# A hybrid decoder layer on eight cores: tanh gates and a new order in the attention stage, V scratch rows without ones, and the last output block closed by quarters

### What is the reference?

```python
DILATIONS = ((128, 1), (512, 4), (2048, 16))
def _branch_inputs(x, pos, norm_g, w_in, ln_g, ln_b):
    z = _rms_norm(x, norm_g) @ w_in
    q, k, v, ga, u, vc, gb = jnp.split(z, SPLITS, axis=-1)
    q = _rope(q.reshape(hs), pos); k = _rope(k.reshape(hs), pos); v = v.reshape(hs)
    u = jax.nn.gelu(u)
    vc = _layer_norm(jax.nn.gelu(vc), ln_g, ln_b)
    return q, k, v, ga, u, vc, gb
...
def _output(o_attn, ga, o_chunk, gb, x, w_out):
    a = o_attn.reshape(B, T, D_ATTN).astype(x.dtype) * jax.nn.silu(ga)
    c = o_chunk * jax.nn.silu(gb)
    return x + jnp.concatenate([a, c], axis=-1) @ w_out
...
    y_prompt = _rms_norm(xp, final_g)
    y_sample = _rms_norm(xs, final_g)
```

### Which lines change?

The gate becomes 0.5 z (1 + tanh(z/2)): one Tanh pass on ScalarE and two scalar-tensor products on VectorE instead of three passes and two products. Four gate tiles are computed among the last rope transposes, ahead of the attention, in the accumulator banks; 43 lie inside and one behind it, and the columns of group B come first. PV follows its scores by three units instead of two (four probability buffers). Sample attention takes two head pairs' worth of columns in one step: 16 steps for 32. The accumulator is closed without a copy: Ln reads the denominators and VectorE the numerators out of PSUM. The scratch rows hold no ones (128 columns for a head pair instead of 192); the ones are set once in SBUF beside the V rows, and the host swaps the two heads of a pair in the weights of V and back in the outputs. The output projection computes the group B half of blocks 0 and 1 first. The sample block is closed in quarters of 512 columns, with the gain multiplied in before the root is known, and the last scaling is shared by two engines.

```diff
 for _c in range(6):
-    GCOLS += [('a', _c), ('b', _c + 2)]
+    GCOLS += [('b', _c + 2), ('a', _c)]
 GCOLS += [('a', 6), ('a', 7)]
 GTILES = [(kind, c, t0, nt) for (kind, c) in GCOLS for (t0, nt) in TSPLIT]
 NG = len(GTILES)
-GPIECES = [(kind, 2 * q) for q in range(4) for kind in ('b', 'a')]
+BGATES = 1 + max(g for g, t in enumerate(GTILES) if t[0] == 'b')
+GPIECES = [('b', 0)] + [(kind, 2 * q + (2 if kind == 'b' else 0)) for q in range(3) for kind in ('b', 'a')] + [('a', 6)]
+LAG = 3
...
-    while roped:
-        ev.append(('F', ROPE_OF[roped.pop(0)]))
+    ev.append(('F', ROPE_OF[roped.pop(0)]))
+    ev += [('G', 0), ('G', 1), ('F', ROPE_OF[roped.pop(0)]), ('G', 2), ('G', 3)]
+    assert not roped
...
+NFIRST = 4
+NQS = 16
...
-    chunks = [(g, j) for g in range(NG - 3) for j in range(16)]
+    chunks = [(g, j) for g in range(NFIRST, NG - 1) for j in range(16)]
+    scored = [4 + 9 * n for n in range(NQS)]
+    share = [1.0 + (0.7 if u in scored else 0.0) + (3.8 if u % 20 == 3 and u > 20 else 0.0) for u in range(160)]
...
-        if ns < 32 and u >= 4 + 4.65 * ns and ns - np_ < 2:
+        if u in scored:
             ev.append(('SQ', ns))
-            if ns % 2 == 1 and ns // 2 + 2 < 16:
-                ev.append(('CK', ns // 2 + 2))
+            if ns + 2 < NQS:
...
+            if j == 0 and g >= NFIRST + 2 and gyu.get(g - 2, 160) > u:
+                break
...
-        if u >= 2:
-            ev.append(('PV', u - 2))
-        if np_ < ns and u >= su[np_] + 3 and 2 <= gpos % 16 <= 13 and gyu.get(gpos // 16 - 1, u) < u:
-            ev.append(('SP', np_, gpos // 16))
+        if u >= LAG:
+            ev.append(('PV', u - LAG))
+        if np_ < ns and u >= su[np_] + 3 and 2 <= gpos % 16 <= 13 and gyu.get(NFIRST + gpos // 16 - 1, u) < u and i not in (3, 4):
+            ev.append(('SP', np_, NFIRST + gpos // 16))
             np_ += 1
-            if np_ % 2 == 0 and np_ // 2 + 1 < 16:
-                ev.append(('CL', np_ // 2 + 1))
-            if np_ == 32:
+            if np_ + 1 < NQS:
...
-        if h >= 1 and i == 1:
+        if h >= 1 and i == LAG - 1:
             ev.append(('XC', h - 1))
-        if h >= 1 and i in (2, 3, 4):
-            ev.append(('FIN', h - 1, i - 2))
+        if h >= 1 and i in (4, 5):
+            ev.append(('FIN', h - 1, i - 4))
         if h >= 1 and i in (6, 7):
             ev.append(('FM', h - 1, i - 6))
-        if late and made and u >= late[0][0] + (3 if GTILES[late[0][1]][0] == 'a' else 0):
+        if h < 7 and i in (9, 11, 13, 15):
+            ev.append(('QZ', h + 1, (i - 9) // 2))
+        if late and made and u >= late[0][0] + (3 if GTILES[late[0][1]][0] == 'a' else 0) and late[0][1] < NG - 3:
...
-    ev += [('PV', 158), ('PV', 159), ('XC', 7)]
-    ev += [('GY', g) for _, g in late[made:]]
-    ev += [('GM', g) for _, g in late]
-    for g in range(NG - 3, NG):
-        ev += [('G', g, 0, 16), ('GE', g), ('GY', g)]
-        if g == NG - 3:
-            ev += [('FIN', 7, part) for part in range(3)] + [('FM', 7, e) for e in range(2)]
-    ev += [('GM', g) for g in range(NG - 3, NG)]
-    assert np_ == 32, np_
+    ev += [('PV', 160 - n) for n in range(LAG, 0, -1)]
+    g = NG - 1
+    ev += [('GY', q) for _, q in late[made:]]
+    ev += [('XC', 7), ('G', g, 0, 16)]
+    ev += [('FIN', 7, 0), ('GE', g), ('FIN', 7, 1), ('FM', 7, 0), ('GY', g), ('FM', 7, 1)]
+    ev += [('GM', q) for _, q in late] + [('GM', g)]
...
-    vscr = nc.dram_tensor("vscr", [3072, 8 * 192], BF16, kind="Internal").ap()
+    vscr = nc.dram_tensor("vscr", [3072, 8 * 128], BF16, kind="Internal").ap()
...
-        Vt = A.bf(37 * 192).rearrange("p (m c) -> p m c", m=37)
+        Vo = A.bf(37 * 192 + 64)
+        Vt = Vo[:, 64:].rearrange("p (m c) -> p m c", m=37)
         KTsP = A.bf(8 * 128).rearrange("p (h t) -> p h t", h=8)
         A.p = s3_mark
-        PTf = [A.bf(512) for _ in range(3)]
+        PTf = [A.bf(512) for _ in range(LAG + 1)]
         QZ = [A.bf(2 * 1024).rearrange("p (e t) -> p e t", e=2) for _ in range(2)]
-        rD = A.f32(1024)
+        PTs = [A.bf(144).rearrange("p (s m q) -> p s m q", s=2, m=9) for _ in range(2)]
...
-        XYc = [A.f32(1024) for _ in range(2)]
+        num, rD = A.f32(1024), A.f32(1024)
...
+            if g < NFIRST:
+                return ps[:, g * 512:g * 512 + GTILES[g][3]]
...
+                if ev[0] == 'G':
+                    g = ev[1]
+                    kind, c, t0, nt = GTILES[g]
+                    w, cs = gpiece(g)
+                    E.wait_ge(s_wg[w % 3], 16)
+                    E.wait_ge(s_mixd, 9)
+                    for j in range(16):
+                        ins = E.matmul(out=gbank(g), lhsT=WG[w % 3][:, j, cs:cs + 128], rhs=xnT[:, j, t0:t0 + nt], start=(j == 0), stop=(j == 15))
+                    ins.then_inc(s_g, 1)
...
+                    if u == 0:
+                        E.wait_ge(s_gf, NFIRST)
+                        E.wait_ge(s_v1, 2)
...
-                            ins = E.matmul(out=to, lhsT=Vt[:, vt, 64 * e:64 * e + 128], rhs=PTf[u % 3][:, pc].rearrange("p (r i) -> p r i", i=to.shape[2]), start=(u % 20 == 0 and n < 2), stop=False, skip_group_check=True)
+                            ins = E.matmul(out=to, lhsT=Vo[:, 192 * vt + 128 * (1 - e):192 * vt + 128 * (1 - e) + 128], rhs=PTf[u % (LAG + 1)][:, pc].rearrange("p (r i) -> p r i", i=to.shape[2]), start=(u % 20 == 0 and n < 2), stop=False, skip_group_check=True)
...
-                    for m in range(8):
-                        E.matmul(out=ps_sample(it)[:, m, :], lhsT=KTq[it // 2 % 2][:, it % 2, 128 * m:128 * m + 128], rhs=QsBD[:, b, hp, :], start=True, stop=True)
-                    E.matmul(out=ps_sample(it)[:, 8, :], lhsT=KTsP[:, hp, :], rhs=QsBD[:, b, hp, :], start=True, stop=True).then_inc(s_qk, 1)
+                    for sub in range(2):
+                        hp = it // 4 * 2 + sub
+                        for m in range(8):
+                            E.matmul(out=ps_sample(it)[:, sub, m, :], lhsT=KTq[it % 2][:, sub, 128 * m:128 * m + 128], rhs=QsBD[:, b, hp, :], start=True, stop=True)
+                        ins = E.matmul(out=ps_sample(it)[:, sub, 8, :], lhsT=KTsP[:, hp, :], rhs=QsBD[:, b, hp, :], start=True, stop=True)
+                    ins.then_inc(s_qk, 1)
...
+                    for sub in range(2):
+                        hp = it // 4 * 2 + sub
+                        o = pN[:, 8 * sub:8 * sub + 8]
+                        for m in range(8):
+                            E.matmul(out=o, lhsT=Vc[it % 2][:, m, 128 * sub:128 * sub + 128], rhs=PTs[s][:, sub, m, :], start=(m == 0), stop=False)
+                        E.matmul(out=o, lhsT=Vs[0:16, hp * 128:hp * 128 + 128], rhs=PTs[s][0:16, sub, 8, :], start=False, stop=True)
                     E.wait_ge(s_ssum, it + 1)
-                    E.matmul(out=pD, lhsT=onesf, rhs=PTsum[s][:, 0:8], start=True, stop=True).then_inc(s_spv, 1)
-
-            for b in range(9):
+                    E.matmul(out=pD, lhsT=onesf, rhs=PTsum[s], start=True, stop=True).then_inc(s_spv, 1)
+
+            for b, j0, j1 in [(0, 8, 16), (1, 8, 16), (0, 0, 8), (1, 0, 8)] + [(b, 8, 24) for b in range(2, 9)]:
...
-                if b == 0:
-                    E.wait_ge(s_xc, 8)
-                    E.wait_ge(s_yc, 8)
-                if b == 1:
+                if b == 0 and j0 == 8:
+                    E.wait_ge(s_xc, 16)
+                    E.wait_ge(s_yc, 16)
+                    E.wait_ge(s_gm, BGATES)
+                if b == 1 and j0 == 8:
                     E.wait_ge(s_exp, len(SLOTS))
                     E.wait_ge(s_gf, NG)
-                    E.wait_ge(s_sos, 32)
+                    E.wait_ge(s_sos, NQS)
+                if b == 0 and j0 == 0:
+                    E.wait_ge(s_gm, NG)
+                    E.wait_ge(s_fm, 16)
+                    E.wait_ge(s_sgm, 1)
...
-                parts = [(q, j) for q in range(4) for j in range(8, 16)] + [(q, j) for q in range(4) for j in range(8)]
-                if b >= 1:
-                    parts = [(q, j % 16) for q in range(4) for j in range(8, 24)]
-                for n, (q, j) in enumerate(parts):
-                    if b == 0 and q == 0:
-                        if j == 8:
-                            E.wait_ge(s_gm, NG)
-                            E.wait_ge(s_sgm, 1)
-                        if j == 0:
-                            E.wait_ge(s_fm, 32)
-                        E.wait_ge(s_wo[j], 32 if j in (15, 0, 1) else 16)
-                    lh = QTA[:, j, b * 128:b * 128 + nt] if j < 8 else CT[:, j - 8, b * 128:b * 128 + nt]
-                    rh = wo_rows(j)[q // 2][:, (q % 2) * 512:(q % 2 + 1) * 512]
-                    ins = E.matmul(out=po[0:nt, q * 512:(q + 1) * 512], lhsT=lh, rhs=rh, start=(j == 8), stop=(j == 7))
-                ins.then_inc(s_po, 1)
+                for q in range(4):
+                    for j in range(j0, j1):
+                        j = j % 16
+                        if b == 0 and q == 0:
```

(173 more changed lines are left out.)

127 lines of the change are left out of this document (53 added, 74 removed).

### Where does the old version spend its time?

How to read it: one execution, slowest core, us unless ns; L and a number is a source line. 1 busy time by engine, 2 the same in 40 slices (tenths; PEclk the granted TensorE clock), 3 DMA queues, 4 the chain that set the end, 5 groups by cost and what they waited for, 6 DMA issues and landing times.

```text
span 1103.0 us, 19397 instructions; the slowest of 8 cores (1081.6 to 1103.0 us)
## 1 busy us (share of the span) xinstructions
PE 952.3 (86%) x6320; PEld 517.7 (47%) x6320; DVE 538.5 (49%) x909; ACT 450.7 (41%) x791; POOL 224.1 (20%) x240
## 2 busy tenths in 40 slices
PE   1569998999999899988799987887788868799996
PEld 1235444455554444434465434564565546544442
DVE  2456303554665560168613766465665645513333
ACT  2344232345445223344312224675676647711111
POOL 1123201211243661032201530121221211100000
PEclk9989999999999999989999998898999979999998
DMA  9998012243244249900692954598999977534431
GB/s 216 191 217 175 30 51 87 92 151 110 104 145 150 83 81 217 185 3 1 103 173 42 120 65 83 96 171 152 168 175 160 175 150 134 116 133 170 151 119 48
DMA packets 105760, 137.68 MB, mean 125 GB/s; under 512 B 42416, under 2 KB 88752, under 8 KB 100240
## 3 DMA queue, kind: packets, MB, share of 16 engines
q0 software_dynamic: 45136, 55.62, 34.2%
q1 hardware_dynamic: 51248, 67.12, 20.6%
q10 hardware_dynamic: 9280, 13.70, 3.6%
HBM read 165.44 MB, written 26.54 MB: 174 GB/s over the span
## 4 chain that ended last, share of the span: by engine, by line
PE 63%; DMA 14%; DVE 8%; ACT 7%; issue 6%; ACTq 1%; POOL 0%; DVEq 0%; SPq 0%; POOLq 0%
PE ps L665 32%; PE ps L797 12%; PE ps L741 5%; DMA arena<-vscr 5%; DMA arena<-w_in 5%; PE ps L663 5%; PE ps L711 2%; PE ps L728 2%; ACT arena L897 2%; PE ps L649 2%; DMA vscr<-arena 1%; PE ps L675 1%; DVE arena L1002 1%; DMA arena<-b_s 1%; DVE arena L1102 1%
## 5 line engine op out<-in xcount | busy, mean ns | idle before, releaser
L665 PE MATMUL ps<-arena 128*128 128x512 bf16 (+1 forms) x2176 | 494.9, 385 | 29.7 <-DMA arena<-w_in 10.3
L665 PEld LDWEIGHTS ps<-arena 128*128 128x128 bf16 (+1 forms) x2176 | 209.9, 98 | 278.9 <-issue 48.6
L1195 POOL TENSOR_TENSOR arena<-arena 128x512 f32<-128x512 f32 (+1 forms) x68 | 101.3, 1489 | 309.6 <-ACT arena L839 307.9
L741 PE MATMUL ps<-arena 128*128 128x344 bf16 (+1 forms) x768 | 148.6, 323 | 1.2 <-DVE arena L1134 0.5
L797 PE MATMUL ps<-arena 128*128 128x512 bf16 (+1 forms) x576 | 127.1, 384 | 4.9 <-DVE arena L1138 4.9
L897 ACT ACTIVATE arena<-ps 128x512 bf16<-128x512 f32 x160 | 92.1, 591 | 90.5 <-PE ps L711 88.4
L988 DVE TENSOR_TENSOR arena<-arena 128x256 f32<-128x256 f32 (+1 forms) x68 | 67.9, 999 | 121.1 <-ACT arena L839 119.7
L1088 DVE TENSOR_TENSOR arena<-arena 128x512 bf16<-128x512 bf16 x160 | 66.9, 423 | 88.6 <-ACT arena L897 87.5
L826 ACT ACTIVATE arena<-ps 128x512 bf16<-128x512 bf16 (+1 forms) x68 | 39.0, 574 | 149.7 <-PE ps L675 149.1
L741 PEld LDWEIGHTS ps<-arena 128*128 128x128 bf16 x768 | 74.1, 101 | 39.6 <-issue 6.9
L797 PEld LDWEIGHTS ps<-arena 128*128 128x128 bf16 (+1 forms) x576 | 56.4, 98 | 75.4 <-issue 8.9
(11 more groups left out here) (107 smaller groups left out, 890.7 us busy)
## 6 DMA issues: line engine op xcount, KB each, us to landing
arena<-w_in POOLq DMA_DIRECT2D x10, 2048.0 KB, 23.7
arena<-x_halo SPq DMA_DIRECT2D x16, 1024.0 KB, 8.4
arena<-x_own SPq DMA_DIRECT2D x16, 1024.0 KB, 5.0
vscr<-arena ACTq DMA_DIRECT2D x48, 192.0 KB, 1.9
arena<-w_in POOLq DMA_DIRECT2D x8, 1024.0 KB, 18.5
arena<-ckt POOLq DMA_DIRECT2D x16, 512.0 KB, 10.3
arena<-cvt POOLq DMA_DIRECT2D x16, 512.0 KB, 9.5
y_own<-arena SPq DMA_DIRECT2D x8, 1024.0 KB, 4.0
```

The source lines that it names most:

```text
L665: ins = E.matmul(out=nbank(k)[0:nt, :], lhsT=xnT[:, j, t0:t0 + nt], rhs=W[:, j, :], start=(j == 0), stop=(j == 15))
L741: ins = E.matmul(out=gbank(g), lhsT=WG[w % 3][:, j, cs:cs + 128], rhs=xnT[:, j, t0:t0 + nt], start=(j == 0), stop=(j == 15))
L1195: E.tensor_tensor(out=rt_.rearrange("p (h f) -> p h f", h=8)[0:nt], in0=raw_.rearrange("p (h f) -> p h f", h=8)[0:nt], in1=C, op=ALU.mult) ...
```

### What were the times without the change?

| what | before |
|---|---|
| time, median of 3 runs | 1103.99 us (1101.82 to 1104.65) |
| the profiled execution: time, span of its slowest core | 1104.6 us, 1103.0 us |
| busy in the span: PE, DVE, ACT, POOL | 952.3, 538.5, 450.7, 224.1 us |
| granted TensorE clock of the cores, mean | 0.956 to 0.975 of full speed |
| chain of work that ended last, by engine | PE 63%, DMA 14%, DVE 8%, ACT 7%, issue 6% |
| 700 to 960 us: PE, DVE, ACT busy | 209.17, 147.76, 168.68 of 260 us |
| 700 to 960 us: granted clock, DMA engines busy | 0.94, 0.88 |
| gate passes on ACT (L925, L927, L929), 48 each | 22.0, 23.6, 23.6 us |
| TensorE's wait ahead of the output projection, for L1138 | 4.9 us |

### What happened to the run time?

The edit saved 2.6% of the run time.

The changed kernel takes 1074.3 us (median of 4 runs, 1071.2 to 1089.84) against 1102.9 us for the kernel before in the same comparison: ratio 0.9741, 95% interval 0.9689 to 0.9793. The profiled execution has a slowest core of 1072.9 us against 1103.0 us; the mean of the eight spans went from 1092.9 to 1062.0 us. In some executions, as in the one of 1089.84 us, the cores of one die run at a lower clock and take longer; ratios and mean spans in this document leave such executions out.

A forecast was written before the change was run, and what follows sets the result against it. TensorE was taken to bound the attention stage, followed only by the output projection and closing chain. Waits, work that goes and that chain gave 35 us off, about 7 us back: 1076 us, range 1060 to 1094 us.

The forecast's parts named there:

- The sum: TensorE's waits in the attention stage, its work that goes and the closing chain: 35 us off, about 7 us back.
- The entry: At the attention stage's start, 5.0 us of waiting for the query copy goes, as gate tiles run there: 5 us off.
- Inside the stage: In attention, waits for gate product (11.4 us), mask (8.2) and score bank (7.4): 15 of these 27 us off.
- Two tables: In the attention stage, Ln and Tanh may need different tables: up to 16 loads of 1.28 us, mostly beside TensorE.
- The closing: Wait ahead of the output projection 4 us off; last block's closing chain 4 us off; f32 denominator products 6.6 us off.
- The step that failed: In attention, V loads lose a third of their bytes but no packets, so the 12.9 us of V waits stay.
- 7 were forecast for everything: About 7 us come back against the savings, with more V waits in a shorter stage and table loads named.
- The way to the other side: Two table loads for each of 43 inside gate tiles, some 45 us reaching TensorE: about 1120 us; slower had chance 0.07.

### Why was the prediction right, and where one step of it was wrong?

**The main cause of the gain is the reordered and shortened work, not the Tanh gates and not the narrower V rows.** V rows are the attention's values, loaded from scratch rows in HBM. With the exp, ln, exp gates and the scratch rows of 192 columns put back, so that only the new order, the shorter sample steps and the new closings stay, the kernel took 0.9822 (0.9761 to 0.9882) of the time of the kernel before; the full change took 0.9741 (0.9689 to 0.9793). So this part gives 1.8 of 2.6 per cent by the middle of the intervals, about two thirds. Tanh gates alone in the old kernel took 0.9973 (0.9935 to 1.001) and rows without ones alone 0.9962 (0.9936 to 0.9988). How the first part splits was read from the profile of the kernel that has it alone, not run apart. Its mean span is 18.8 us shorter: 12.2 us up to the output projection (305.3 to 293.1), of which the f32 denominator products, 32 instead of 64, are 6.7 us on the slowest core (13.3 to 6.6); 2.3 us in the projection (126.8 to 124.5); and 4.3 us behind its last product (10.8 to 6.5).

The three gains add to 2.4%, close to the 2.6% together. The means of the eight cores' spans add less well: they fell by 18.6, 2.5 and 3.5 us apart and by 32.5 us together, so some 8 us come only when the parts stand together. The Tanh gates alone had 20 table loads in the old kernel's stage, 25.7 us of ScalarE, to make up for.

**The sum came out, in part by luck.** The prediction summed TensorE's waits in the attention stage, its work that goes and the closing chain, and forecast 28 us less. Measured, on the mean of the eight cores, the waits fell from 61.5 to 42.6 us (18.9), the f32 denominator products from 13.3 to 6.8 us (6.5, on the slowest cores), and the chain behind the last product from 10.8 to 6.5 us (4.3). That makes 29.7 us, beside a fall of the mean span of 30.9 us and of the median of 28.6 us. So waits, work and closing chain are the right things to sum. But the terms inside missed in both directions, as the next paragraphs show, and for one part there was no term: the output projection itself took 2.3 us less (126.8 to 124.5), with a granted clock of 0.98 before and 1.00 after. In the kernel before, the clock stood at 0.50 for the first 5 us behind the wait of 4.9 us ahead of the projection (965 to 970 us, core 1).

**The entry.** The prediction took 5 us off for gate tiles that run beside the last rope steps. The waits there fell from 9.0 to 1.0 us, as the wait for the last rope add went with that for the query copy, and TensorE was busy 19.2 instead of 12.9 of the 22 us from 650 to 672 us (means of the cores). Under-sized by 3 us.

**Inside the stage.** The prediction took off 15 of the 27 us that the sample sums waited for the gate product, the products with V for the mask, and the sample scores for their bank. On the mean of the cores the waits for gate product, mask and a unit's exponential together, 27.3 us, became 17.9: 9.4 us less, so this term was over-sized by 5.6 us. Two waits that the prediction did not name made up for it: that for a sample step's exponential went altogether (4.8 us), and that for the accumulator copies in a closing fell from 8.5 to 6.4 us. The gate product did not get cheaper to wait for at all (13.0 us before and after): the waits moved from the sample sums to the gate tiles. The reason lies in a head pair's closing, where its sums are divided by their denominators. There the chain of waits of the changed kernel reads (start, us; L944 is the Ln, L958 the Tanh, L938 a unit's exponential):

```profile
743.96 0.24 PE ps L755 x4
...
744.32 1.28 ACT L944
745.61 0.35 ACT arena L944
...
747.70 0.60 ACT arena L938
748.31 0.66 ACT L958
...
749.61 0.81 ACT arena L958 x2
```

ScalarE loads the table of Ln (1.28 us), takes two logarithms of 1.0 us, one exponential, and loads the table of Tanh (0.66 us of that load is on the chain) before it opens a gate.

**Two tables.** The prediction said that Ln and Tanh may need different tables, up to 16 loads of 1.28 us, mostly beside TensorE. The count is exact: 8 loads at the Ln, 8 at the Tanh. The Trainium skill, page "ScalarE: Activation LUTs", section "Table sets: the hidden batching unit", puts exp with tanh into one set and exp with ln into another. The trace agrees: no load stands between a Tanh and an Exp, and in the kernel before, with exp, ln and exp for every gate, the whole stage has one load. "Mostly beside TensorE" holds for some 60% of it: with Tanh in place of Ln (a kernel that leaves out the logarithm), so that no load is left in the closings, TensorE waited 8.2 us less for the gate product at the gate tiles and for the accumulator copy (17.5 to 9.2 us), of 20.5 us of loads. The time did not fall all the same (0.9731, 0.9681 to 0.9781), and the waits for V rose from 15.4 to 28.5 us.

**The closing.** The wait ahead of the projection was forecast to lose 4 us and lost 3.5 (5.1 to 1.6); closing the last block in quarters was forecast at 4 us and gave 4.3; halving the denominator products at 6.6 us and gave 6.5.

**The step that failed: what the bytes of V cost.** The prediction argued that the V loads lose a third of their bytes but none of their packets, so that TensorE's waits for them stay. It was right that a shorter stage would meet more of them: on the mean of the cores they grew from 5.7 to 15.4 us, 9.7 us given back where 7 were forecast for everything. It was wrong that bytes do not count. With 192 columns put back into the changed kernel the waits for V were 25.8 us, for the same packets. Each figure of these waits is from one profiled execution. The mean of the cores' spans, over all timed executions, lay 21.9 us under the kernel before instead of 32.5. On the slowest core, which is what the kernel's time counts, the loss is 0.5% (0.9794, 0.9748 to 0.9839, against 0.9741, 0.9689 to 0.9793) and not separated from nothing. That bytes cost shows in the queue of these loads (packets, MB, share of the 16 engines, 700 to 940 us), first in the kernel before, core 1:

```profile
q1 hardware_dynamic: 30480, 11.50, 23.6%
```

then in the old kernel with the narrower rows alone, core 2, and in the changed kernel, core 2:

```profile
q1 hardware_dynamic: 30480, 7.67, 17.8%
q1 hardware_dynamic: 31519, 8.34, 17.9%
```

Of 240 us times 16 engines, that is 29.7 ns for a packet of 377 B, 22.4 ns for one of 252 B and 21.8 ns for one of 265 B, on average. The first two have the same number of packets: half more bytes take a third more time. So a packet's time has a part that goes with its bytes, and the prediction put that part at nothing. The Trainium skill, page "DMA: Bandwidth & Descriptors", section "How a descriptor splits into AXI transactions", has a row that starts at a multiple of 256 B cut into pieces of 256 B and a leftover; a row of 256 B is then one piece and one of 384 B two. The trace agrees in direction: 384 B rows cost more, though a third more and not twice as much.

**Two limits that trade.** The stage has two limits close to each other: the exchange between TensorE, ScalarE and VectorE, and the V rows, whose buffer is loaded again only when the products with its old rows are done, on DMA engines that are busy nine tenths of the time (0.92 of 700 to 940 us before, 0.90 after, means of the cores). In the changed kernel the slowest cores are those that wait most for V: the four cores of 1068.4 to 1072.9 us waited 18.4 to 21.5 us for V, the two of 1047.5 and 1049.4 us 7.7 and 6.8 us. In the kernel before, three cores waited under 4 us for V, among them one of 1095.1 us. Four kernels in the new order show the trade, in mean waits of TensorE for the other engines and for V, and in the mean of the cores' spans (us):

| new order with (three passes: exp, ln, exp gates) | other engines | V | sum | mean span under the kernel before |
|---|---|---|---|---|
| three passes, 192 columns | 46.2 | 2.1 | 48.3 | 18.6 |
| three passes, 128 columns | 45.8 | 3.4 | 49.2 | 20.1 |
| Tanh, 192 columns | 25.5 | 25.8 | 51.3 | 21.9 |
| Tanh, 128 columns (the change) | 27.2 | 15.4 | 42.6 | 32.5 |

Tanh frees about 20 us of waits in either, and V takes back all of it at 192 columns and 12 us at 128. This explains why the Tanh gates, the part that takes most work off an engine, give so little of the time, and why they give most beside the narrower rows. The spans differ by more than the waits: TensorE's busy time up to the projection also changes, 247.3 us with three passes and 237.2 us with Tanh at 128 columns. With three passes the granted clock was 0.58 from 672 to 680 us and 0.85 from 680 to 700 us, with Tanh 0.84 and 0.98. That is some 5 us of the full clock; the rest of the 10 us is not explained. One of the V loads stands on the chain of waits of the changed kernel, behind its issue at L1354:

```profile
703.73 0.52 SPq L1354
...
705.36 25.73 DMA arena<-vscr
...
731.34 0.58 PE ps L755 x2
```

**The way to the other side** was two loads for each gate tile in case Tanh and Exp share no table, at about 1120 us. The trace has no load between them, so it did not come.

What stays open: how much of the 1.8% the third step in flight, the early gate tiles and the shorter sample steps each give, and what the stage would take with the V rows in two buffers; neither was tried.

### What carries over to other kernels?

Work taken off an engine in a stage with two near limits was worth little more than the distance to the second one: look at what a faster stage will wait for (here a single-buffered load on nearly full DMA engines) and widen that in the same change. Here the order (a third step in flight, independent tiles placed in a gap, fewer and larger small steps) won back more than making the gate's operation shorter did. When a sum of waits comes out, compare its terms one by one and the stages too: here a term 5.6 us too large was made up for by waits that nobody had named. Where a function of another table stands in a closing that everything waits for, count both loads, there and back, at that place.
